# A fused two-block transformer kernel: where a tile's value products stand between two tiles' logits and transposes

**Profile.** The page is one execution under the profiler, slowest core; times in us unless marked ns, Lnnn a source line. Parts: engine busy times, 40 slices in busy tenths (PEclk is TensorE's granted clock), DMA queues, the critical chain, the costliest instruction groups (busy, mean ns, idle before and its releaser), DMA issues.

```text
span 1473.0 us, 20187 instructions
## 1 busy us (share of the span) xinstructions
PE 1458.4 (99%) x7164; PEld 1159.3 (79%) x7164; DVE 962.0 (65%) x1509; ACT 668.1 (45%) x1104; POOL 37.8 (3%) x75
## 2 busy tenths in 40 slices
PE   9999999999999999999999999999999999999998
PEld 7877888888888887777778888888888777777766
DVE  5656777777766657555557777777776666666663
ACT  7435444444442244444444444444232466665561
POOL 0000000000001120000000000000111000000000
PEclk9999999999999999999999999999999999999999
DMA  6323222232247722111122323223676311112122
GB/s 234 118 97 115 72 95 93 98 100 100 94 148 240 240 81 82 58 58 58 60 84 72 100 100 100 91 95 121 228 234 213 126 58 58 58 58 67 63 80 78
DMA packets 43189, 159.19 MB, mean 108 GB/s; under 512 B 4916, under 2 KB 5428, under 8 KB 43128
## 3 DMA queue, kind: packets, MB, share of 16 engines
q1 hardware_dynamic: 33768, 126.40, 25.7%
q0 software_dynamic: 8208, 29.89, 6.1%
q10 hardware_dynamic: 1152, 2.10, 0.4%
HBM read 156.27 MB, written 2.10 MB: 108 GB/s over the span
## 4 chain that ended last, share of the span: by engine, by line
PE 92%; DVE 4%; DMA 2%; ACT 2%; issue 1%; POOL 0%; SPq 0%; ACTq 0%; DVEq 0%; POOLq 0%
PE ps L376 17%; PE ps L375 17%; PE ps L377 17%; PE ps L391 5%; PE ps L393 5%; PE ps L392 5%; PE ps L1786 3%; PE ps L1788 3%; PE ps L1787 3%; PE ps L478 2%; PE ps L554 2%; PE ps L542 2%; PE ps L1965 2%; PE ps L1724 1%; PE ps L1726 1%; PE ps L1725 1%
## 5 line engine op out<-in xcount | busy, mean ns | idle before, releaser
L301 DVE TENSOR_TENSOR wl<-raw,wh 128x1024 fp32r<-128x1024 f32 (+3 forms) x198 | 253.4, 1280 | 127.9 <-ACT wh L295 127.7
L295 ACT CAST wh<-raw 128x1024 fp32r<-128x1024 f32 (+3 forms) x198 | 217.8, 1100 | 228.6 <-PE ps L377 194.8
L375 PE MATMUL ps<-xh,wh 128*128 128x512 f32 x720 | 281.1, 390 | 0.6 <-DVE hb L1343 0.6
L377 PE MATMUL ps<-xh,wl 128*128 128x512 f32 x720 | 280.1, 389 | 0.0
L376 PE MATMUL ps<-xl,wh 128*128 128x512 f32 x720 | 280.1, 389 | 0.0
L375 PEld LDWEIGHTS ps<-xh,wh 128*128 128x128 f32 x720 | 135.1, 188 | 30.0 <-issue 2.0
L376 PEld LDWEIGHTS ps<-xl,wh 128*128 128x128 f32 x720 | 135.1, 188 | 28.6 <-issue 0.5
L377 PEld LDWEIGHTS ps<-xh,wl 128*128 128x128 f32 x720 | 135.1, 188 | 27.8
L391 PE MATMUL ps<-xh,wh 128*128 128x512 f32 x344 | 142.9, 415 | 0.9 <-DVE wl L301 0.9
L375 PE MATMUL ps<-hth,wh 128*128 128x512 f32 x352 | 136.9, 389 | 0.0
L376 PE MATMUL ps<-htl,wh 128*128 128x512 f32 x352 | 136.9, 389 | 0.0
(11 more groups left out here) (303 smaller groups left out, 2405.2 us busy)
## 6 DMA issues: line engine op xcount, KB each, us to landing
raw<-w_a_f SPq DMA_DIRECT2D x44, 512.0 KB, 3.2
raw<-w_b_f SPq DMA_DIRECT2D x44, 512.0 KB, 3.2
row<-w_c_rows POOLq DMA_DIRECT2D x32, 512.0 KB, 4.7
row<-w_ada_rows POOLq DMA_DIRECT2D x24, 512.0 KB, 4.8
raw<-w_a_f SPq DMA_DIRECT2D x16, 704.0 KB, 4.1
raw<-w_b_f SPq DMA_DIRECT2D x16, 704.0 KB, 4.1
raw<-w_b_pair SPq DMA_DIRECT2D x18, 512.0 KB, 3.2
raw<-w_front SPq DMA_DIRECT2D x16, 512.0 KB, 3.2
```

The lines of the kernel that those rows point to most:

```text
L295: nc.scalar.copy(wh[:, s, :width], raw[:, s, :width]).then_inc(w_hi, 1)
L301: nc.vector.tensor_tensor(wl[:, s, :width], raw[:, s, :width], wh[:, s, :width].bitcast(F32), ALU.subtract).then_inc(w_lo, 1)
L375: nc.tensor.matmul(dst, a, h(k), start=(k == 0), stop=False)
L377: mm = nc.tensor.matmul(dst, b, h(k), start=False, stop=(k == total - 1))
```

**Timings so far.**

| | us |
|---|---|
| median of 3 runs | 1475.89 |
| lowest and highest run | 1475.56, 1476.13 |
| the profiled execution, whole | 1474.75 |
| its span | 1473.0 |
| TensorE busy in it | 1458.4 |
| VectorE busy | 962.0 |
| ScalarE busy | 668.1 |

**Computes.**

```
# memory attention, 4 heads, 256 keys
logits = einsum("bqhd,bkhd->bhqk", q, k) * HEAD_DIM ** -0.5
o = einsum("bhqk,bkhd->bqhd", softmax(logits), v)
# forgetting attention, 12 heads, causal
logits = where(qpos >= kpos, q k^T * scale + c[q] - c[k], -inf)
outs.append(einsum("bhqk,bkhd->bqhd", softmax(logits), v[:, :q1]))
# stick breaking, 8 heads of 64
a = where(mask, exp(log_sigmoid(z) + rem), 0);  o = einsum('bhqk,bhkd->bhqd', a, v)
# differential, 4 heads, values of 128
o = einsum('bhqk,bhkd->bhqd', p1 - lam * p2, v)
```

**Patch.**

`pe_pairs` is edited, and nothing else. `values` is no longer written at odd steps. At an even step t = 2i, i >= 2, the values of tile i - 2 are written behind `logits(i)` and ahead of `turned` of tile i - 1; the values of the last tile stand behind the loop.

```diff
                 if not odd and i < TT:
                     logits(i)
+                if not odd and i >= 2:
+                    values(i - 2)
                 if not odd and i >= 1:
                     turned(2 * i - 2)
                     turned(2 * i - 1)
                 between(t)
-                if odd and i >= 1:
-                    values(i - 1)
+            values(TT - 1)
```

**Outcome.** New time over old: 1.0022, so close to no change.

| | before | changed |
|---|---|---|
| median, us | 1474.64 | 1478.05 |
| lowest and highest | 1472.09, 1477.85 | 1476.40, 1481.20 |
| runs | 20 | 20 |

The ratio of changed to before is 1.0022, 95% interval 1.0015 to 1.0028: slower, by 2.2 to 4.1 us with 3.2 in the middle, which is just beyond the bound of 0.2%; the interval reaches to both sides of it. (The two medians are 3.4 us apart.) The 20 runs of before hold the three shown ahead of the prediction; their median lies 1.25 us lower than that of the three.

What follows compares the result with a forecast made beforehand. TensorE's own stream was taken to bound the kernel. The terms 1.98 - 0.14 + 0.92 + 0.40 = 3.16, so 3.2 us, on the median 1475.89 gave 1479.1 us; range 1477.5 to 1480.6.

Steps and rivals of the forecast that it cites:

- a switch: On TensorE, a border between operations using the array in different shapes; values start 90 ns later behind a projection.
- The price in `fx`: At 12 `fx` places, one more switch each: 50 + x ns longer, 1.98 us, less 0.14 for `vnb` waits.
- x: In `fx` and `sb`, extra time before the next start with values behind masks; taken as 115 ns, range 90 to 180.
- The price in `sb`: At 8 `sb` places, one more switch each, 115 ns, 0.92 us; nothing added for `tri`.
- `ma`, `mb`: At 8 places in `ma` and `mb`, equal switch counts: 0, with 50 ns either way at each.
- `df`: At 8 `df` places, equal switch counts: 0, with 50 ns either way at each.
- The added wait: Second `mb` unit, step 4: logits, now first, wait for the last exponential of tile 1, +0.40 us.
- The last `df` unit: Step 6: exponentials end some 0.3 us after logits could start, taken out of a wait two steps later: 0.
- Rival 2: Logits at four places of two short `fx` units also wait for exponentials: 4 x 0.40 more, 1480.7; chance 0.07.
- rival 1: The added switch behind the short masks is free, x = 0: 0.86 us, 1476.8; chance 0.12.
- rival 3: Earlier logits let VectorE and ScalarE run ahead; four `df` waits, 2.9 us, go, x = 0: 1473.9; chance 0.04.
- a few tenths: Sign of a wrong prediction: TensorE's waits at line 2006 or 391 shrink by more than this.

Runs made afterwards that it cites:

- Experiment 4: Changed kernel with the values moved between the logits and the bias or masks, in all units; 1475.76 against 1474.02 us before, ratio 1.0007.
- experiment 6: Kernel before, without the exchange, values(2) moved behind step 9 next to values(3) in 11 units, turned tiles in two buffers; 1471.23 against 1474.87 us, ratio 0.9985.
- experiment 5: Changed kernel with the exchange left out in the second `mb` unit only; 1476.97 us, single run.
- experiment 2: Kernel before with the exchange in the four `sb` units alone; 1477.5 us, single run.
- experiment 1: Kernel before with the exchange in the six `fx` units alone; 1476.0 us, single run.

**Why the prediction was right.**

The forecast, 1479.1, was 1.05 above the median of 1478.05, inside the range; the difference that it stood for, +3.2 us, is what the ratio (3.2) and the trace (3.20) give. The 1.05 is the level, 1475.89 of three runs against 1474.64 of 20, which is 1.25, less the 0.2 by which the medians lie further apart than forecast. By its steps:

- **TensorE's stream is the time, and a switch is what counts in it.** Right. Experiment 4 gives the price back with the order Q, V kept; experiment 6 wins 3.4 us in the trace by taking borders away, with the reservation made there. The Trainium skill, "TensorEngine Tiling (Array Packing)", section "Key Properties", says that changing the tiling mode drains the engine, and the trace agrees: M-V, which no row before showed, costs 90 ns more than M-T.
- **The price in `fx`.** 2410 + x with x = 115 was 2525; measured 2505, x about 92. The miss is x. I had taken 115 for both kinds, close to the 120 that rows 8 gave for two masks; behind four masks it is the low end, the price of the same border behind a projection. At the two places where values(0) had waited for `vnb` the gain was right: 2429 and 2423 to 2505. Sum of the 12 places 1.58, term of the prediction 1.84.
- **The price in `sb`.** 8 x 115 = 0.92 was forecast, 1.09 measured: x is 121, which the working for two masks had as 120 before I rounded it to 115, and `tri` is 11 to 18 ns longer behind V, which I had put at nothing. This second term is the larger part of the miss.
- **`ma`, `mb`.** Nothing, as forecast: 1950 and 1951 ns before and after.
- **`df`.** Put at nothing, with 50 ns either way for each place, and it took nearly all of the 50: +46 and +50. This is the term that was wrong in kind. Counting borders says 0, and the count is right: P-Q takes 90 ns more than P-V did. But the border V-Q that goes gives back only 35: V-Q took 312 and 535 ns (steps 4 and 6), V-T takes 276 and 500, with no border at either end of V, and its columns are 213 and 427. So V keeps 63 to 73 ns beyond its columns. What is new there is that V stands behind masks of 128 columns and not behind a projection of 512. In the first `df` unit, step 4, the load of V's weights begins 0.23 us ahead of V in before (1320.79 and 1321.02) and only 0.06 ahead in the changed kernel (1328.70 and 1328.76). My reading is that less of this load is hidden behind a short mask than behind a long projection; that is argued and not shown, no run isolates it. Turning, 6 to 10 ns shorter, gives the rest back. The six places of the first three units add 0.30; of that, two waits at line 391 take 0.10 back. In the last unit the places hang on waits, and it is 0.04 shorter than before. With 0.07 by which the rest of the first three units lasts longer, the stage comes to 0.23, which is the 0.24 of the rounded rows, and not to 8 x 0.048 = 0.38.
- **The added wait.** Right to the digit: 0.40, Q 50 ns behind ScalarE's end, and experiment 5 takes it away alone. Rival 2, four more such waits in the short `fx` units, didn't come.
- **The last `df` unit.** As forecast, the logits of step 6 now wait (0.26, for the exponentials), and the wait two steps later is shorter by 0.42.
- **Rivals 1 and 3.** The masks do not hide the switch, so rival 1 is out. The waits at lines 2006 and 391 shrank by 0.6 in all, 0.48 of it at line 2006. That is more than "a few tenths", which the prediction had named as a sign of its being wrong; but 0.42 of it is one wait in the last `df` unit, and the new wait of 0.26 and the longer places ahead of it use nearly all of that up. Of the 2.9 us of rival 3 only 0.04 in that unit and 0.10 at line 391 were won.

That the total comes out to 0.04 us is partly luck, because the misses have both signs: `fx` 0.26 less than forecast, `sb` 0.17 and `df` 0.24 more. And of the +1.98 that the `fx` and `mb` places add (1.58 + 0.40), 0.11 comes back in the projections of step 5, some 20 ns behind each place of step 4.

**What to carry to other kernels.**

On a TensorE that never waits, look at the distances between starts at every border between array shapes, and count borders before counting anything else: here one of them costs from 0.09 to 0.22 us, and groups of one shape that stand together pay once. An exchange that leaves the count alone cost nothing in `ma` and `mb` and 0.05 us a place in `df`, and it can add a wait, where the operation that comes first now depends on another engine. Read a change of a few us by stretches between the same instructions, since two executions of one kernel can differ by more in places that the change doesn't touch.

**What the runs showed of the hardware.**

**The clock can fall behind a wait of 1.7 to 1.9 us, and doesn't always.** In the first `sb` unit, step 2, TensorE waits once for VectorE, ahead of every exchanged place of the `sb` units, and the length of this wait varies from run to run: 1.43 us in before, 1.81 in the changed kernel, 1.10 to 1.91 in the experiments. It isn't the change that makes it longer: up to this place experiment 2 is the kernel of before, and its wait is 1.84. With the changed kernel and experiments 2 and 4 the granted clock fell soon after it. The stretches behind that wait, of the changed kernel, then of before:

```profile
1178.40:1182.00 3.60, 3.58 (x13) 2.86 (x14) 2.16 (x7) 2.84 (x10) 0.00 (x0) 0.77 0.00 0
1182.00:1185.00 3.00, 3.00 (x10) 2.10 (x8) 2.30 (x5) 0.86 (x1) 0.00 (x0) 0.70 0.00 0
```

```profile
1174.60:1179.00 4.40, 4.29 (x20) 3.52 (x21) 2.91 (x9) 3.64 (x10) 0.00 (x0) 1.00 0.00 0
```

Projections that start 0.23 us apart at 2.4 GHz start 0.42 apart there, at 1.2 GHz (experiment 2):

```profile
1174.93 0.33 PE L1969 MATMUL ps<-sph,minus 128*128 128x128 f32 x1 [1.84 <-DVE spl L1621]
...
1176.84 0.63 PE L393 MATMUL ps<-xh,wl 128*128 128x512 f32 x1
1177.26 0.63 PE L391 MATMUL ps<-xh,wh 128*128 128x512 f32 x1
```

Of the 1.96 us by which that stretch is longer in the changed kernel, 0.38 are the wait and some 1.6 the clock. Waits of 1.43, 1.48, 1.65 and 1.10 left the clock at 2.4 GHz, and 1.81, 1.84 and 1.91 didn't; but 1.80, in experiment 6, left it too. The same happened in the changed kernel's execution at 71 us, ahead of the `ma` units, behind a wait of 1.73 (the row of the wait, then two stretches):

```profile
70.05 0.39 PE L1725 MATMUL ps<-memhb,wh 128*128 128x256 f32 x1 [1.73 <-DVE wl L301]
...
70.00:72.00 2.00, 1.95 (x12) 1.96 (x13) 1.91 (x3) 0.00 (x0) 0.00 (x0) 0.76 0.43 123
72.00:75.00 3.00, 3.00 (x19) 3.00 (x17) 0.28 (x1) 0.22 (x1) 0.00 (x0) 0.59 0.83 262
```

The same wait was 1.63 in before, 1.69 in experiment 1 and 1.70 in experiment 2, and the clock stayed at 2.4 GHz. Before's first projection behind it starts at 70.05 too, and the whole of the 1.49 us of the start lies behind that point. So the length of the wait alone doesn't decide: 1.73 brought the clock down and 1.80 didn't. What does, the runs don't tell. It is a matter of single executions: the run times of the changed kernel with a mean clock of 1.000 are 1476.4 to 1478.2, those with 0.998 are 1480.0 to 1481.2. The two falls together make the profiled execution the longest of the changed kernel, 3.2 us above its median.

**Not every border has the same price.** Values ahead of a new neighbour, by what they come later than the operation that has no border there: 90 ns behind a projection, 92 behind four masks, 121 behind two. From values of 128*128 to the logits some 108 ns beyond the columns, to the 4*128 bias 218. A 128*64 block alone between projections and turning costs 0.30 us, its two borders and its own start together, by experiment 6.
